# Gated linear attention: all four heads in one pass, the state as moving operand in column strips, the head norm along the free axis

## The diff under test

All four heads run through one block. V is turned earlier, in the block of the gates, where ACT copies it out. The prompt state of every chunk is kept in a buffer of its own (`state(h, c)`). The queries become the weights (128 rows x 32 columns) and the state is moved through them, 256 columns at a time; head h writes PSUM partitions 32h to 32h + 31, so the output lies with (head, token) on the partitions and the value index along the free axis. For the samples, `qm` holds the queries of one sequence among zeros, 32 columns wide. The outer products are made two heads to a PSUM bank, in a ring of three banks, 32 key rows at a time. ACT makes four masked key sets with a per-partition scale in place of POOL's 64 selects. The norm is a sum along the free axis (ACT squares, DVE reduces), its root 10 values per partition; ACT and DVE scale, PE turns the result back, DVE multiplies it by the gated gate. The state stores start within the block, and `linear` waits for them at its end.

```diff
-    sp_ = view(m.ring, 15104, H, DV)
+    sp_ = view(m.arena, KA * T, H, DV)
...
+            for j, (t0, n) in enumerate(TILES):
+                if j == 2:
+                    pe.wait_ge(v_kept, 1)
+                for c in range(8):
+                    mm = pe.transpose(m.psum[0:n, 4 + 2 * (j % 2) + c // 4, (c % 4) * P:(c % 4 + 1) * P],
+                                      proj[:, VA + c, t0:t0 + n], m.ident[:, :])
+                mm.then_inc(v_turned, 1)
...
+    def out(c, h):
+        return m.psum[32 * h:32 * h + 32, c // 2, DV * (c % 2):DV * (c % 2) + DV]
...
+            for b in range(B):
+                sp.wait_ge(taken, 8 * b + 8)
+                sp.dma_start(O["s_gla_S"][0, b].rearrange("h d e -> d h e"), ss[:, b, :, :]).then_inc(stored, 16)
+            sp.dma_start(O["p_gla_S"][0, 0].rearrange("h d e -> d h e"), sp_).then_inc(stored, 16)
...
+            pe.wait_ge(masked, H)
+            for odd in range(2):
+                for c in range(odd, 10, 2):
+                    j, r0 = c // 4, (c % 4) * GC
+                    for h in range(H):
+                        mm = pe.matmul(out(c, h), att[r0:r0 + GC, h, j, r0:r0 + GC], vt[r0:r0 + GC, j, h, :],
+                                       start=(odd == 0), stop=False, skip_group_check=True, tile_position=(r0, 32 * h))
+                mm.then_inc(intra, 1)
+                pe.wait_ge(intra, odd + 1)
+
+            def outer(u, heads, keys, values, r0):
+                if u >= 3:
+                    pe.wait_ge(taken, 2 * (u - 3) + 2)
+                for i, h in enumerate(heads):
+                    mm = pe.matmul(m.psum[:, 5 + u % 3, DV * i:DV * i + DV], keys(h), values(h), start=True, stop=True,
+                                   tile_position=(r0, 0))
+                mm.then_inc(upd, 1)
...
+                if c:
+                    pe.wait_ge(taken, 8 * (c - 1) + 4)
+                    for h in range(H):
+                        mm = pe.matmul(out(c, h), qi[:, h, c * GC:(c + 1) * GC], state(h, c - 1), start=False,
+                                       stop=c % 2 == 1, skip_group_check=True)
...
+                for h in range(H):
+                    mm = pe.matmul(out(8 + b // 4, h), qm[:, h, b, :], ss[:, b, h, :], start=False, stop=b == B - 1,
+                                   skip_group_check=True)
...
+            for i in range(4):
+                act.activation(km[0:64, :, i, :], kt[0:64, 2], ACT.Copy, scale=seq_of[0:64, i:i + 1]).then_inc(keys_made, 1)
...
+                        if c == 0:
+                            dve.tensor_copy(state(h, 0), ps).then_inc(taken, 1)
+                        else:
+                            dve.scalar_tensor_tensor(state(h, c), state(h, c - 1), ebl[:, h, c:c + 1], ps, ALU.mult,
+                                                     ALU.add).then_inc(taken, 1)
...
+                dve.drain()
+                if c >= 3 and c % 2:
+                    reduce((c - 3) // 2)
+            reduce(3)
+            reduce(4)
+            dve.drain()
+            dve.tensor_scalar(ssum, ssum, 1.0 / DV, EPS, ALU.mult, ALU.add)
...
+            for k in range(5):
+                dve.wait_ge(scaled_act, k + 1)
+                dve.tensor_scalar(o_n[:, 2 * k + 1, :], m.psum[:, k, DV:2 * DV], rstd[:, 2 * k + 1:2 * k + 2], None,
+                                  ALU.mult).then_inc(scaled_dve, 1)
...
+        with signal(m, "states_stored") as stored:
+            gla(nc, m, I, O, stored)
+            linear(nc, m, I["l0_w_out"][0], DC, lambda k: proj[:, GA + k if k < 8 else GG + k - 8, :], stored=stored)
```

More of the change, by code:

```diff
@@ L275, in vector, with linear @@
                                      self.rstd, ALU.mult, ALU.mult).then_inc(self.normed, 1)
-def linear(nc, m, weights, kc, rhs, copy_to=None, conv=None, norm=None, fill=None):
+def linear(nc, m, weights, kc, rhs, copy_to=None, conv=None, norm=None, fill=None, stored=None):
     kg = kc // KPS
@@ L1139, in _ @@
             act.activation(ab, ab, ACT.Ln, bias=1.0).then_inc(lnd, 1)
+            for j, (t0, n) in enumerate(TILES):
+                act.wait_ge(v_turned, j + 1)
+                act.copy(vt[0:n, j].rearrange("p h e -> p (h e)"),
+                         m.psum[0:n, 4 + 2 * (j % 2):6 + 2 * (j % 2), :].rearrange("p a b -> p (a b)")).then_inc(v_kept, 1)
             act.wait_ge(dd, 1)
@@ L1182, in _ @@
             for j, (t0, n) in enumerate(TILES):
[L1183 to L1187, removed]
-                for h in range(H):
[L1189 to L1207, removed]
+                for h in range(H):
+                    mm = pe.transpose(m.psum[0:n, 5 + j, h * P:(h + 1) * P], kh[:, h, t0:t0 + n], m.ident[:, :])
+                mm.then_inc(k_turned, 1)
             for h in range(H):
@@ new lines, in _ @@
+            for k in range(5):
+                pe.wait_ge(scaled_act, k + 1)
+                pe.wait_ge(scaled_dve, k + 1)
+                for i in range(2):
+                    for e in range(2):
+                        mm = pe.transpose(m.psum[:, k, (2 * i + e) * P:(2 * i + e + 1) * P], o_n[:, 2 * k + i, e * P:(e + 1) * P],
+                                          m.ident[:, :])
+                mm.then_inc(turned, 1)
+        @block.scalar
+        def _(act):
+            gg = proj[:, GG:GG + 8]
+            act.activation(gg, gg, ACT.Silu)
+            act.wait_ge(blocks_made, 1)
+            act.wait_ge(k_kept, 3)
+            for i in range(4):
+                act.activation(km[0:64, :, i, :], kt[0:64, 2], ACT.Copy, scale=seq_of[0:64, i:i + 1]).then_inc(keys_made, 1)
+            act.drain()
+            for c in range(8):
+                act.activation(proj[:, GG + c, :], proj[:, GG + c, :], ACT.Copy, scale=param(m, "l0_gla_norm_g", c))
+            act.drain().then_inc(gated, 1)
+            for k in range(5):
+                act.wait_ge(o_done, k + 1)
+                act.activation(o_n[:, 2 * k:2 * k + 2, :].rearrange("p c e -> p (c e)"), m.psum[:, k, :],
+                               ACT.Square).then_inc(squared, 1)
+            act.wait_ge(var, 1)
+            act.activation(rstd, ssum, ACT.Sqrt).then_inc(root, 1)
+            act.wait_ge(inverted, 1)
+            for k in range(5):
+                act.activation(o_n[:, 2 * k, :], m.psum[:, k, 0:DV], ACT.Copy, scale=rstd[:, 2 * k:2 * k + 1]).then_inc(
+                    scaled_act, 1)
@@ new lines, in _, with reduce @@
+                    last = dve.tensor_tensor(att[0:n, h, j, 0:n], m.psum[0:n, h, j * P:j * P + n], mask[0:n, 0:n], ALU.mult)
+                last.then_inc(masked, 1)
+            for b in range(B):
+                t0 = T_P + T_S * b
+                last = dve.tensor_copy(qm[:, :, b, T_S * (b % 4):T_S * (b % 4 + 1)], qi[:, :, t0:t0 + T_S])
+            dve.drain().then_inc(queries_made, 1)
+            def reduce(k):
+                dve.wait_ge(squared, k + 1)
+                dve.tensor_reduce(ssum[:, 2 * k:2 * k + 2].unsqueeze(2), o_n[:, 2 * k:2 * k + 2, :], AX_X, ALU.add)
```

186 lines of the change are left out of this document (73 added, 113 removed).

## The computation

```python
def gla_chunked(q, k, v, lg, S0):
    ...
    def step(S, inp):
        qc, kc, vc, gc = inp
        bc = jnp.cumsum(gc, axis=2)
        o = jnp.einsum('bhtd,bhde->bhte', qc * jnp.exp(bc), S)
        decay = jnp.exp(jnp.where(mask, bc[:, :, :, None, :] - bc[:, :, None, :, :], -jnp.inf))
        att = jnp.einsum('bhtd,bhsd,bhtsd->bhts', qc, kc, decay)
        o = o + jnp.einsum('bhts,bhse->bhte', att, vc)
        bl = bc[:, :, -1:, :]
        S = jnp.exp(bl[:, :, 0, :])[..., None] * S + jnp.einsum('bhsd,bhse->bhde', kc * jnp.exp(bl - bc), vc)
        return S, o
...
    yb = head_rmsnorm(o, gla_norm_g) * jax.nn.silu(g.astype(jnp.float32))
    y = jnp.concatenate([ya, yb], axis=-1).astype(xn.dtype) @ w_out
```

## Where the time went without the edit

| | |
|---|---|
| median of 3 runs | 3510.55 us (3509.45 to 3514.45) |
| profiled execution | 3512.0 us, span 3510.3 us |
| PE busy | 3024.9 us, 86% of the span |
| DVE, ACT, POOL busy | 1003.8, 487.5, 90.8 us |
| granted TensorE clock, mean | 0.897 |

### Profiler output for the unedited kernel

One profiled execution on the slowest core, in us unless ns is written; L12 is line 12 of the kernel. 1 busy time (PEld: TensorE's weight loads), 2 busy tenths in 40 slices (PEclk: granted clock), 3 DMA queues, 4 the chain that ended last, 5 costly groups with the idle time before them and its releaser, 6 DMA issues. The chain is left out here.

```text
span 3510.3 us, 35738 instructions
## 1 busy us (share of the span) xinstructions
PE 3024.9 (86%) x13501; PEld 1735.4 (49%) x13501; DVE 1003.8 (29%) x2101; ACT 487.5 (14%) x845; POOL 90.8 (3%) x198
## 2 busy tenths in 40 slices
PE   7999849697799779999997877997897897869995
PEld 4777526474333257767675225445444543623333
DVE  1200142302111132320104555445445545021113
ACT  2000310002111111100102112112111111021112
POOL 0000000000000000000000000000000000000000
PEclk9999955698899989999998877997998898979996
DMA  4334210434899843334332982992894796389994
GB/s 165 120 119 170 101 50 0 140 106 174 338 360 356 350 153 122 117 78 132 124 116 79 411 347 92 390 410 75 322 405 157 256 405 264 104 343 368 358 384 154
DMA packets 289674, 764.70 MB, mean 218 GB/s; under 512 B 45744, under 2 KB 89356, under 8 KB 278004
## 3 DMA queue, kind: packets, MB, share of 16 engines
q1 hardware_dynamic: 278636, 709.51, 54.3%
q0 software_dynamic: 6688, 48.24, 3.6%
q10 hardware_dynamic: 4224, 5.24, 0.4%
HBM read 673.04 MB, written 215.70 MB: 253 GB/s over the span
## 5 line engine op out<-in xcount | busy, mean ns | idle before, releaser
L345 PE MATMUL psum<-x_norm,ring 128*128 128x320 f32 x2304 | 624.9, 435 | 8.0 <-DVE x_norm L274 8.0
L345 PEld LDWEIGHTS psum<-x_norm,ring 128*128 128x128 f32 x2304 | 440.0, 191 | 192.9 <-issue 11.9
L2223 DVE SCALAR_TENSOR_TENSOR ring<-ring,small,psum 128x512 f32<-128x512 f32 x512 | 355.4, 744 | 409.7 <-PE psum L2157 408.8
L1572 PE MATMUL psum<-x_norm,ring 128*128 128x320 f32 x1024 | 278.8, 435 | 6.5 <-DMA ring<-in_l_w_up 6.5
L1572 PEld LDWEIGHTS psum<-x_norm,ring 128*128 128x128 f32 x1024 | 195.2, 191 | 88.7 <-DMA ring<-in_l_w_up 7.0
L345 PE MATMUL psum<-arena,ring 128*128 128x320 f32 x768 | 211.0, 438 | 31.4 <-DMA ring<-in_l_w_out 22.9
L2157 PE MATMUL psum<-ring 72*128 72x512 bf16 x512 | 182.0, 404 | 33.0 <-DVE ring L2223 23.6
L672 PE MATMUL psum<-ring,x_norm 128*64 128x512 f32 x896 | 197.0, 595 | 0.0
L2146 PE MATMUL psum<-ring,x_norm 128*32 128x256 f32 x2048 | 172.6, 410 | 25.6 <-DMA ring<-in_state_mlstm_C 24.8
L345 PEld LDWEIGHTS psum<-arena,ring 128*128 128x128 f32 x768 | 147.9, 193 | 94.4 <-issue 34.9
L672 PE MATMUL psum<-arena,x_norm 128*64 128x512 f32 x768 | 168.5, 594 | 0.0
(11 more groups left out here) (396 smaller groups left out, 2825.4 us busy)
## 6 DMA issues: line engine op xcount, KB each, us to landing
ring<-in_state_mlstm_C SPq DMA_DIRECT2D x256, 512.0 KB, 7.9
out_s_m_C<-ring SPq DMA_DIRECT2D x256, 512.0 KB, 6.6
ring<-in_l_w_up SPq DMA_DIRECT2D x64, 1024.0 KB, 5.2
ring<-in_moe_w_gate SPq DMA_DIRECT2D x112, 512.0 KB
ring<-in_moe_w_up SPq DMA_DIRECT2D x112, 512.0 KB
arena<-in_moe_w_down SPq DMA_DIRECT2D x112, 512.0 KB
arena<-in_moe_w_gate SPq DMA_DIRECT2D x96, 512.0 KB
arena<-in_moe_w_up SPq DMA_DIRECT2D x96, 512.0 KB
```

The costliest lines, as they stand in the source:

```text
L345: mm = pe.matmul(m.psum[:, cb * TPB + t, 0:T], slots[:, s, k, t * P:(t + 1) * P], rhs(g * KPS + k), start=(g == 0 and k == 0), stop=(g == ...
L1572: mm = pe.matmul(m.psum[:, t, 0:T], slots[:, s, k, t * P:(t + 1) * P], m.XN[:, KPS * s + k, :], start=(s == 0 and k == 0), stop=(s == SLOT ...
L2223: dve.scalar_tensor_tensor(part_c, part_c, wcol[:, h, bass.ds(b, 1)], m.psum[:, 5 + e, :], ALU.mult, ALU.add).then_inc(updated, 1)
```

## Forecast, written ahead of the run

PE was taken to bound GLA's pair loop. Stage terms 6.5 + 5.7 + 37.8 + 11.3 + 5.7 = 67.0 us replace 196.8; less 3 us for hand-offs, 127 saved: 3384 us, range 3371 to 3427 (forecast's own 3372 to 3398).

## Measured

Run time went down by 3.1%.

| | before | after |
|---|---|---|
| median | 3512.5 us (3509.45 to 3515.6, 4 runs) | 3403.31 us (3397.36 to 3405.23, 4 runs) |
| profiled execution, span | 3512.0 us, 3510.3 us | 3404.03 us, 3402.0 us |
| granted clock, mean | 0.897 | 0.91 |
| first transpose of `kh` or V to first projection matmul | 196.8 us | 89.6 us |
| from there to the end of the span | 2824.0 us | 2822.0 us |

The ratio is 0.9694 (0.9682 to 0.9706): 109 us less. 107.2 us of it lie in the stage that the change rewrites. The time is inside the predicted range but 19 us above the forecast, and outside the forecast's own range of 3372 to 3398; the stage was to take 67.0 us and took 89.6.

The account below looks back on a forecast made before the run.

Parts of the forecast that it names:

- Which clock?: Step choosing the changed loop's clock: upper, not as certain, since outer products would stream 256 columns nearly without a break.
- rival 1: Clock stays low in scores' part and loop, as outer products use 32 of 128 rows: 36.4 us more, 3420; chance 0.19.
- rival 3: Loop's outer products on different key rows overlap, DVE sets the chunk's pace: 4 us off, 3380; chance 0.06.
- scores' part: Ahead of the loop: 40 matmuls of 32 rows and 32 columns in ten groups of four, 5.7 us at the upper clock.
- Turning keys, scores, masks: Start of the stage: key transposes, scores and masks, with DVE's fills and copies mostly beside them, 6.5 us.
- Loop: Eight chunks of strips and outer products at the upper clock, less one group of strips, 37.8 us.
- Norm: Behind PE's last outer product: updates, reductions, root, scalings, transpose and gate products, 11.3 us, where 27.7 stood before.
- 3 us given back for hand-offs: Allowance for unpriced hand-offs between PE and DVE, taken off the 129.8 us gain to leave 127 saved.
- two prices of a chunk: One loop chunk, two groups of strips and eight outer products: 4.8 us at the upper clock, 8.84 at the lower.
- rival 2: Strips of the scores' part and loop run one after the other, not four together: 32 us more, 3415; chance 0.07.
- V's turning: 24 transposes and three ACT copies moved into earlier idle time: priced at nothing, at most 3.0 us.
- Rival 4: Slower: each of 164 matmuls pays a lone outer product's 1.14 us, 3524; decides from 1.06 us per matmul; chance 0.02.

Follow-up runs that it names:

- e2: The changed kernel with the loop's 15 groups of strip matmuls left out, outer products kept at 32 rows; 3382.0 us, one run.
- e1: The changed kernel with prompt outer products over all 128 key rows and sample ones over all 64, so states sum too many tokens; 3380.89 us, one run.
- e4: The changed kernel with ACT zero-padding key sets to 128 rows for prompt chunks and 64 for samples, outer products over all of them; 3379.86 us.
- e5: The changed kernel plus 32 added 128-row matmuls, one ahead of each pair of outer products and overwritten; 3410.75 us, one run.
- e9: e4 with the prompt's outer products cut to the 64 rows that hold the chunk; 3406.67 us.
- e8: e4 with the prompt's state store issued first, then three of the projection's eight weight blocks loaded within the stage; 3375.78 us.
- e7: e4 with all eight projection weight blocks issued at the loop's end, the prompt's state store behind them; 3382.83 us.
- e10: e4 with the prompt's outer products back on 32 rows, the samples' still on 64; 3412.86 us, one run.

## Review

### Why the prediction came out as it did

**The step that failed: "Which clock?"** The prediction took the upper clock for the changed loop, because its old stretches streamed under half of the time and the new loop would stream "nearly without a break". The loop did stream without a break (63.00 of 63.00 us busy) and read 0.50. e2, with outer products alone, reads 0.50 as well, and e1 and e4, with the same columns in the same order over 128 and 64 rows, read 1.00. So streaming was the wrong measure. That rival 1 named the 32 of 128 rows was right; what spoke against it in the prediction was not. The rows that gave the hope, transposes ahead of the scores and the strips of layer 1, were both work over 128 rows; no row named there shows 32-row work at the upper clock.

**What made up for some of it: rival 3 came as well.** Rival 1 alone would have been 3420. Products on different rows overlapped, so the loop was 63.7 us (500.90 to 564.57), not 69.7, and the scores' part ran at the upper clock and faster than priced: 80 records in 3.08 us, 0.31 for a group of four where the strips of the earlier trace rows take 0.57. The two rivals had been priced as if one excluded the other. The time lies in the stated range because that range was drawn up over rival 1; the forecast's own range it missed by 5 us.

**The sum, term by term.** Turning keys, scores, masks 7.4 us (490.32 to 497.68; 6.5 predicted, 4.65 of it from a stretch at 0.99, while the window from 490 to 494 reads 0.50 here). Scores' part 3.2 (5.7). Loop 63.7 (37.8). Norm, from PE's last outer product to DVE's last product, 564.57 to 574.38, 9.8 (11.3). To the projection's first matmul 5.6 (5.7). That is 89.7 with rounding, where the trace has 89.6. The misses are +0.9, -2.5, +25.9, -1.5 and -0.1: the loop, and so its clock, is the error. Less the 3 us given back for hand-offs, the misses make up the 19 us by which the time was above the forecast. Those 3 us weren't needed: PE shows no idle time in the loop.

**Right.** The two prices of a chunk: 8.84 at the lower clock, measured 8.98 where nothing overlaps, and 4.8 at the upper, measured 4.85 in e4, whose stage of 65.7 us answers to the predicted 67.0. The strips pair four at a time: two groups, 535.05 to 536.91 in the changed kernel's trace, took 1.86 us at 0.50 (2.04 priced), so rival 2 falls. V's turning was hidden: the table load and the copies went into ACT's idle time, of which 2.16 us were left. Rival 4 falls too: the loop's 124 matmuls (60 strips, 64 outer products) took 63.7 us, 0.51 each, where 1.06 would have decided it.

**Right in part by luck: the 4.8 us.** The prediction took 0.46 us for a matmul at the upper clock from 153 records of the projection, but that stretch of the kernel before was not at the upper clock throughout:

```profile
686.40:730.00 43.60, 43.60 (x153) 30.50 (x154) 1.95 (x4) 0.00 (x0) 0.00 (x0) 0.95 0.72 255
```

At 0.216 us a record, as in e4, a matmul costs 0.43, and eight cost 3.45 us in place of 3.67. What was too much there stood in for part of the changes of tile size, 0.20 us each and three to a chunk in e4. In "Which clock?" the "4 x 256" should read 8 x 256, two records for each of four outer products; the total of 2370 is right.

**Wrong in "what would show it".** DVE was to be busy over 80% of the loop; it was 44%, for PE took longer. At the upper clock, in e1, it was 29.42 of 39.00 us, 75%.

**Left open.** Whether 96 rows would do, or 128 for the prompt's products with 32 for the samples', was not tried. Why the clock in e5 took two chunks to rise isn't settled. Nor is what about the rows decides: the records of e5's outer products, with the added ones, use 64 rows on the mean, like all of e9's, and e5's clock rose while e9's stayed at 0.50.

### What to carry to other kernels

A PE that is busy without a break can still sit at the lower clock: read the granted clock of the loop, and look at the rows its matmuls use before the columns. Where a matmul uses few rows and the operand is made on the chip anyway, padding with zeros can pay: the prompt's keys padded to 128 rows and the samples' to 64 added no PE instruction and gave back 23 us here (e4), while 64 rows for both gave back nothing (e9). Loads moved into the stage ahead paid here when SP had issued them before the stage's last engine was done (e8), and not when it had not (e7).

### What the hardware showed that was not expected

- With PE busy throughout, the clock of the loop went with the rows of the outer products: 0.50 over 63 us with 32 and 32 and with 64 and 64, 0.50 over 70 us with 32 and 64, 1.00 with 128 and 64, with zeros among them or without.
- Matmuls on different row groups overlapped when their sizes were equal (7.45 against 8.98 us a chunk, 32 or 64 rows) and did not when one had 32 and one 64 rows (9.28).
- A change between tile sizes cost 0.30 us at the lower clock (e10) and 0.20 at the upper (e4).
- The 32-row, 32-column tiles took 3.08 us for 40 matmuls at the upper clock, 0.08 each, and the clock read 0.50 for some 3 us behind them even where 128-row work followed (e4, 500 to 503).
